# Attention's query blocks in ascending order, the rwkv output product first, narrower rotary table loads

## The chip, the cores and the metric

The kernel runs on one core of one Trainium2 chip. The metric is device time in microseconds (us) of one execution, taken as the median of several. Engines are named as in the profile: PE (TensorE, matmul), PEld (its weight load), DVE (VectorE), ACT (ScalarE), POOL (GpSimd), SP (SyncE, which issues all DMAs here).

## The reference, cut to what matters

Two transformer-like blocks on 1024 tokens of width 1024, in float32. The change lies in the second one, in its mixer, which adds two branches:

```python
def causal_block_attention(q, k, v, scale):
    """q,k: (B,S,H,Dqk), v: (B,S,H,Dv). Sweeps 128-query blocks over the causal key prefix."""
    S = q.shape[1]
    outs = []
    for blk in range(S // Q_BLOCK):
        q0 = blk * Q_BLOCK
        kend = q0 + Q_BLOCK
        qb = q[:, q0:kend]
        s = jnp.einsum('bqhd,bkhd->bhqk', qb, k[:, :kend]).astype(jnp.float32) * scale
        mask = jnp.arange(kend)[None, :] <= (q0 + jnp.arange(Q_BLOCK))[:, None]
        s = jnp.where(mask, s, jnp.float32(-1e30))
        prob = jax.nn.softmax(s, axis=-1).astype(v.dtype)
        outs.append(jnp.einsum('bhqk,bkhd->bqhd', prob, v[:, :kend]))
    return jnp.concatenate(outs, axis=1)
...
        y_a = mla_branch(z_mla, cos, sin, ...)      # ends in  o @ w_o_mla
        y_b = rwkv7_branch(z_rwkv, ...)             # a recurrence over the tokens, ends in  y @ w_o_rwkv
        gate_a, gate_b = jnp.split(jax.nn.sigmoid(z_gate), 2, axis=-1)
        x = x + (gate_a * y_a + gate_b * y_b) @ w_out[i]
```

Attention has 8 heads, 96 elements for q and k (64 plain, 32 rotated by the rotary tables cos and sin), 64 for v. The rwkv branch is a recurrence with a 64x64 state for each of 8 heads, which the kernel works in 16 chunks of 64 tokens.

## The kernel before, in words

Each engine has its own program, written as generators (`att_tensor`, `att_vector`, `att_scalar`, `scan_tensor`, ...). What stands in these generators is the order in which the engine works; engines wait for one another by semaphores (`wait_ge`), and each works strictly in its own order. A dense float32 product is three passes over operands that were split in a high and a low part (`hi`, `lo`): ACT copies the high part, DVE subtracts to get the low part, and PE multiplies hi*hi, lo*hi and hi*lo.

**q and k (`qkv_*`, L3023 to L3160).** q needs 16 tiles of 512 columns on PE (L3070 to L3072). DVE drains each with two instructions, which read `sin_t` in partitions 96 to 127 (into `rot`) and `cos_t` in partitions 64 to 95 (into `qT`). SP loads both tables whole, 128 partitions of 1024 elements, 512 KB each (L3025, L3026), and behind them the second half of the q weights (L442, 12 small DMAs), the k/v input and more. DVE's first drain waits for both tables. After the second tile ACT and DVE split the second half of the q weights, which PE needs from its ninth tile on. k follows with 16 tiles (L3081 to L3083).

**Attention (L3164 to L3420).** The work is cut in 64 units: one query block `i` (128 queries, `i`+1 key tiles of 128) and one head each, the eight heads of a block in a row. `blocks` sets the order, 7 down to 0. A unit n is: scores (PE L3244 in one or two pieces of up to 512 keys, with the mask added by L3247), maximum (DVE L3372, one per piece), exponential (ACT L3311), transposes of the probabilities (PE L3255, one per key tile), copies of them (DVE L3385 for the first four key tiles, ACT L3323 for the rest), product with v (PE L3274). Scores of unit n stand beside transposes of unit n-2 (`TURN`) and the value product of unit n-3 or so (`WEIGH`). Scores use three PSUM banks in turn. v itself is computed once, at unit 1 (`values`, L3234 to L3236, 8 tiles, drained by DVE and ACT). After each block the sums of the exponentials are inverted, spread (ACT L3332), turned (PE L3283), copied to `o_over`, and DVE multiplies (`scale`) into `oT`.

**The rwkv recurrence between them (`scan_*`, L3423 to L3681).** `pace` runs one step of it after each second stop of attention, that is one per unit, for its first 22 steps; from then on two steps per unit:

- steps 0 to 10: `solve` (L2993 on), the inverse of triangular matrices by 31 updates of two instructions each on `ru` and `solve_tmp`. DVE works one half (three updates per step). POOL works the other half; it starts earlier, during the k products, and runs on its own.
- step 11: DVE turns the result (`ra_turned`, L3647). SP writes it to DRAM and reads it back in another layout with six DMAs (L3046 to L3057).
- steps 12 to 16: nothing (`GAP`), while these DMAs run.
- steps 17 to 21: `ends`, four pairs of PE products (L3491 of `ra_t` and `inv`, then L3483), which wait for the read-back.
- steps 22 to 75: the recurrence. A chunk takes three steps: PE `sx` and `sy`, then `su`, then `ss` and `yu` (L3501), each followed by a DVE instruction that PE's next step waits for (`xs`, `us`, `s_now`). Every fourth chunk starts a normalisation (`norm`, L3524, L3530, L3538), at whose end POOL works two instructions of 2.35 us on `y_wkv`.

So the recurrence begins at unit 22 and ends at unit 48. Units 49 to 63 run without it.

**After attention (`mix2_*`, L3696 on).** Four products of 96 matmuls each with the weights of `wt_o`: blocks 0 and 1 are `w_o_mla` on `oT`, blocks 2 and 3 `w_o_rwkv` on `y_wkv`; then `w_out` (`wt3`). `gated` multiplies each result with its gate. To have the first product ready when attention ends, attention splits `oT` into `o_hi` and `o_lo` (`split`, L3345, first six blocks at once during the units after block 2, then block by block) and the first weights (`split_w`, L3351). `y_wkv` is split in `mix2_*`, under the mla product (L3759). `load_x` (L3709) brings the residual: the upper four tiles lie where `o_hi` lies, so they wait for the mla product.

## Time and profile before

| | us |
|---|---|
| median of 3 runs | 2797.4 (2796.89 to 2797.85) |
| the profiled execution | 2795.52 |
| its span | 2793.7 |
| PE busy in it | 2670.7 (96%) |
| DVE busy | 1814.4 (65%) |
| attention with the recurrence, from first scores to the first output product | 1567.56 to 1852.36, 284.8 |

All positions below are us from the start of the span. The page has a row of PE's granted clock in 40 slices, which is full in 39 of them; a finer cut shows the stretches where it is not.

### The profile page before, as it was taken

To read this page: it belongs to the slowest core of one execution; us is meant where nothing else is said; L and a number is where in the kernel's file an instruction comes from. 1 tells how busy PE (TensorE), PEld (TensorE's weight loads), DVE (VectorE), ACT (ScalarE), POOL (GpSimd) and SP (SyncE) were. 2 spreads that over 40 slices of the span, in tenths; PEclk is the share of its full clock that TensorE was granted. 3 is DMA by queue.
4 is the path that set the end of the run, shared out by engine and by line. 5 is a ranking of instruction groups with operands and counts; after the bars stand their busy time and mean duration, and the time that the engine had idled before them with its cause. 6 is when DMAs were issued, how large, how long until landed. Compare 5 with 4: busy or idle time off the path is not lost.

```text
span 2793.7 us, 37901 instructions
## 1 busy us (share of the span) xinstructions
PE 2670.7 (96%) x15116; PEld 2159.5 (77%) x15116; DVE 1814.4 (65%) x2323; ACT 971.5 (35%) x1338; POOL 392.0 (14%) x344
## 2 busy tenths in 40 slices
PE   7889999999999999999999899889999999999998
PEld 6677888888787878877777667668888887888876
DVE  7995777777657555446554666645499886765454
ACT  5144443333323421025344353332342332433422
POOL 2000122222100000000001602203112221000121
PEclk9999999999999999999999999989999999999999
DMA  5152223233487523245558124334234436986411
GB/s 189 27 134 98 72 88 110 95 109 114 156 311 270 171 82 124 76 141 162 159 155 221 40 62 157 117 128 158 76 113 163 151 143 232 358 318 236 140 46 61
DMA packets 301837, 402.34 MB, mean 144 GB/s; under 512 B 65152, under 2 KB 179712, under 8 KB 299360
## 3 DMA queue, kind: packets, MB, share of 16 engines
q1 hardware_dynamic: 301664, 399.93, 42.6%
q8 instruction: 121, 1.98, 0.3%
q14 instruction: 52, 0.43, 0.0%
HBM read 278.90 MB, written 121.21 MB: 143 GB/s over the span
## 4 chain that ended last, share of the span: by engine, by line
PE 82%; DVE 10%; ACT 3%; issue 2%; DMA 1%; SPq 1%; POOL 0%; DVEq 0%; ACTq 0%; POOLq 0%
PE bank L888 8%; PE bank L891 8%; PE bank L889 8%; PE bank L865 6%; PE bank L866 6%; PE bank L867 6%; PE bank L1947 5%; PE bank L1949 5%; PE bank L1948 5%; PE bank L2541 2%; PE bank L2542 2%; PE bank L2543 2%; PE bank L3244 2%; DVE w_lo L183 1%; DMA w_raw<-f_scratch 1%
## 5 line engine op out<-in xcount | busy, mean ns | idle before, releaser
L888 PE MATMUL bank<-hi,hi 128*128 128x512 f32 x1008 | 392.8, 390 | 2.7 <-ACT kept L2003 1.4
L183 DVE TENSOR_TENSOR w_lo<-w_raw,w_hi 128x2048 fp32r<-128x2048 f32 (+3 forms) x123 | 255.9, 2096 | 164.8 <-ACT w_hi L456 91.9
L1947 PE MATMUL bank<-w_hi,w_hi 128*128 128x512 f32 x756 | 296.8, 393 | 12.2 <-DVE hT L183 4.9
L1948 PE MATMUL bank<-w_lo,w_hi 128*128 128x512 f32 x756 | 296.3, 392 | 0.0
L1949 PE MATMUL bank<-w_hi,w_lo 128*128 128x512 f32 x756 | 296.3, 392 | 0.0
L865 PE MATMUL bank<-op_hi,w_hi 128*128 128x512 f32 x608 | 239.1, 393 | 2.4 <-DVE gates L923 1.5
L866 PE MATMUL bank<-op_lo,w_hi 128*128 128x512 f32 x608 | 237.8, 391 | 0.0
L867 PE MATMUL bank<-op_hi,w_lo 128*128 128x512 f32 x608 | 237.6, 391 | 0.0
L889 PE MATMUL bank<-block_lo,hi 128*128 128x512 f32 x576 | 224.1, 389 | 0.0
L891 PE MATMUL bank<-hi,block_lo 128*128 128x512 f32 x576 | 224.1, 389 | 0.0
L888 PEld LDWEIGHTS bank<-hi,hi 128*128 128x128 f32 x1008 | 189.2, 188 | 43.4 <-ACT kept L2003 2.2
L183 POOL TENSOR_TENSOR sq_sum<-sq_sum,sq 128x1024 f32<-128x1024 f32 (+1 forms) x33 | 69.9, 2119 | 1028.0 <-ACT sq L705 1026.5
L183 POOL TENSOR_TENSOR f_out<-f_out,rs 128x512 f32<-128x512 f32 x78 | 128.9, 1652 | 415.3 <-DVE f_out L183 362.5
L183 DVE TENSOR_TENSOR block_lo<-block,hi 128x512 fp32r<-128x512 f32 (+1 forms) x168 | 133.5, 804 | 82.2 <-ACT hi L556 75.3
L2003 ACT ACTIVATE kept<-bank 128x512 f32<-128x512 f32 x108 | 64.6, 598 | 330.0 <-PE bank L891 329.8
L1947 PEld LDWEIGHTS bank<-w_hi,w_hi 128*128 128x128 f32 x756 | 143.3, 190 | 44.2 <-DVE w_lo L183 6.4
L891 PE MATMUL bank<-hi,sum_lo 128*128 128x512 f32 x432 | 168.1, 389 | 0.0
L889 PE MATMUL bank<-sum_lo,hi 128*128 128x512 f32 x432 | 168.1, 389 | 0.0
L1949 PEld LDWEIGHTS bank<-w_hi,w_lo 128*128 128x128 f32 x756 | 143.2, 189 | 30.0
L1948 PEld LDWEIGHTS bank<-w_lo,w_hi 128*128 128x128 f32 x756 | 143.3, 189 | 29.9
L865 PEld LDWEIGHTS bank<-op_hi,w_hi 128*128 128x128 f32 x608 | 114.9, 189 | 27.5 <-issue 3.4
L867 PEld LDWEIGHTS bank<-op_hi,w_lo 128*128 128x128 f32 x608 | 114.9, 189 | 24.2
(508 smaller groups left out, 5563.1 us busy)
## 6 DMA issues: line engine op xcount, KB each, us to landing
f_scratch<-f_out SPq DMA_DIRECT2D x189, 256.0 KB, 2.0
w_raw<-f_scratch SPq DMA_DIRECT2D x42, 1024.0 KB, 9.6
w_raw<-in_w_ffn_down SPq DMA_DIRECT2D x28, 1024.0 KB, 5.6
record<-record_scratch SPq DMA_DIRECT2D x16, 1024.0 KB, 5.2
block<-in_w_ffn_up SPq DMA_DIRECT2D x16, 1024.0 KB, 5.4
w_raw<-in_w_down SPq DMA_DIRECT2D x14, 1024.0 KB, 5.3
w_raw<-in_w_in SPq DMA_DIRECT2D x13, 1024.0 KB, 6.3
block<-in_w_gate SPq DMA_DIRECT2D x11, 1024.0 KB, 5.2
```

Of the source, the lines that this page charges most:

```text
L183: return e.tensor_tensor(out, x, y, op)
L865: t.matmul(ps[:], hi[:, k, wc], x[0][:, k, xc], start=n == 0, stop=False)
L866: t.matmul(ps[:], hi[:, k, wc], x[1][:, (k + turn) % KD, xc], start=False, stop=False)
L867: last = t.matmul(ps[:], lo[:, k, wc], x[0][:, k, xc], start=False, stop=n == kt - 1)
L888: t.matmul(ps[:], w.hi(q, n)[:, j, :], x.hi(i, n)[:, j, :], start=start, stop=False, skip_group_check=more)
L889: t.matmul(ps[:], w.hi(q, n)[:, j, :], x.part(i, n, lo=1)[:, j, :], start=False, stop=False, skip_group_check=more)
L891: last = t.matmul(ps[:], w.part(q, n, lo=1)[:, j, :], x.hi(i, n)[:, j, :], start=False, stop=end, skip_group_check=more)
L1947: t.matmul(ps[:], ws[0][:, j, wc], xs[0][:, j, :], start=start, stop=False, skip_group_check=more)
L1948: t.matmul(ps[:], ws[0][:, j, wc], xs[1][:, j, :], start=False, stop=False, skip_group_check=more)
L1949: last = t.matmul(ps[:], ws[1][:, j, wc], xs[0][:, j, :], start=False, stop=stop, skip_group_check=more)
L2003: s.activation(F.kept[n // 2][:], psum.tile(F.name, "x", q)[:], ACT.Copy).then_inc(*A.up("kept", q, n))
L2541: t.matmul(ps[:], hi[:, k, :], op[0][:, k, hs(half)], start=k == 0, stop=False)
```

## The change

Three edits. `blocks` becomes ascending, so attention goes from one key tile to eight. `wt_o` holds `w_o_rwkv` in its blocks 0 and 1 and `w_o_mla` in 2 and 3; `split` now splits `y_wkv` into `yr_hi`, `yr_lo` in the last units of attention, after the recurrence; `oT` is split in `mix2_*` under the rwkv product; the gates come in the other order, and the upper residual tiles are loaded behind the last of the four products. The rotary tables are loaded only in the 32 partitions that are read.

```diff
-    wt_o = Weights(nc, "w_o", mem.w_o, [wblock(a[n][0], 0, 4, i * 512, 512) for n in ("w_o_mla_2", "w_o_rwkv_2")
+    wt_o = Weights(nc, "w_o", mem.w_o, [wblock(a[n][0], 0, 4, i * 512, 512) for n in ("w_o_rwkv_2", "w_o_mla_2")
                                         for i in range(2)])
...
-        q.dma_start(cos_t[:], rope_dram[0]).then_inc(*d_rt_in.up(by=16))
-        q.dma_start(sin_t[:], rope_dram[1]).then_inc(*d_rt_in.up(by=16))
+        q.dma_start(cos_t[64:96, :], rope_dram[0, 64:96]).then_inc(*d_rt_in.up(by=16))
+        q.dma_start(sin_t[96:128, :], rope_dram[1, 96:128]).then_inc(*d_rt_in.up(by=16))
...
-    blocks = tuple(reversed(range(SJ)))
+    blocks = tuple(range(SJ))
...
-    def attention(softmax, values, turn, weigh, over, spread, turn_over, scale, split, split_w):
+    def attention(softmax, values, turn, weigh, over, spread, turn_over, scale, split, split_w, behind=0):
...
-            done, left = divmod(n - WEIGH - 1 - NH, NH)
-            if done == SPLIT_FIRST and left < 4:
-                split(done, slice(blocks[done] * P, L), left)
-            elif SPLIT_FIRST < done < SJ and left == 0:
-                split(done, slice(blocks[done] * P, (blocks[done] + 1) * P), slice(0, 4))
-            elif done == SPLIT_FIRST and left >= 4:
-                split_w(left - 4)
+            step = n - WEIGH - 1 - NH * (SPLIT_FIRST + 1) - behind
+            if 0 <= step < 4:
+                split_w(step)
+            elif 4 <= step < 8:
+                split(step - 4)
...
-        def split(b, cols, k):
-            s.wait_ge(*V.of("o", blocks[b]))
-            s.activation(mem.o_hi[:, k, cols], oT[:, k, cols], ACT.Copy).then_inc(*A.up("o hi", b, str(k)))
+        def split(k):
+            if k == 0:
+                after(s, Sn, So)
+            s.activation(yr[0][:, k, :], y_wkv[:, k, :], ACT.Copy).then_inc(*A.up("yr hi", k))
...
-        q.wait_ge(*wt_o.used(1))
-        for i in range(4, KD):
-            load_x(i)
...
         for b in range(4):
             wt3.load_at(q, b)
+            if b == 0:
+                q.wait_ge(*wt_o.used(3))
+                for i in range(4, KD):
+                    load_x(i)
...
-        for w, (x, name, ready) in enumerate(((o_, "mla", lambda k: Sa.V.of("o lo", SJ - 1)),
-                                              (yr, "rwkv out", lambda k: Sy.V.of("yr lo", k)))):
+        for w, (x, name, ready) in enumerate(((yr, "rwkv out", lambda k: Sa.V.of("yr lo", k)),
+                                              (o_, "mla", lambda k: Sy.V.of("o lo", k)))):
...
-        wt_o.split_hi(s, 1)
-        after(s, Sn, So)
         for k in range(4):
-            s.activation(yr[0][:, k, :], y_wkv[:, k, :], ACT.Copy).then_inc(*A.up("yr hi", k))
-        wt_o.split_hi(s, 2)
+            s.activation(o_[0][:, k, :], oT[:, k, :], ACT.Copy).then_inc(*A.up("o hi", k))
+        for b in (1, 2):
+            wt_o.split_hi(s, b)
```

Where instructions stand now. First DVE, behind the copies of v, where the solve goes on. Before, between two of its steps stand the maximum of a unit of block 7 in two pieces, their combination, and a copy of four key tiles:

```order
L183 TENSOR_TENSOR ru_266<-ru_266,solve_tmp_270 128x6x26
L3372 TENSOR_REDUCE stat_320<-bank 128x1 x2
L183 TENSOR_TENSOR stat_320<-stat_320 128x1
L3385 COPY probT_305<-bank 128x512
L183 TENSOR_TENSOR solve_tmp_270<-ru_266,nu_265 128x175
```

The same place in the changed kernel, with a unit of block 0:

```order
L183 TENSOR_TENSOR ru_266<-ru_266,solve_tmp_270 128x6x26
L3372 TENSOR_REDUCE stat_320<-bank 128x1
L3385 COPY probT_305<-bank 128x128
L183 TENSOR_TENSOR solve_tmp_270<-ru_266,nu_265 128x175
```

The solve's instructions are the same; what stands between them is one key tile in place of eight.

Second PE, at unit 17, where the first product of `ends` (L3491) stands. Before, the unit has six key tiles and the transposes of a unit of block 6 before it:

```order
L3244 MATMUL bank<-kT_263,qT_262 128x512
L3244 MATMUL bank<-kT_263,qT_262 128x256
L3247 MATMUL bank<-causal_315,ident_r_316 128x128
L3255 MATMUL bank<-ident_49,prob_297 128x128 x7
...
L3491 MATMUL bank<-ra_t_267,inv_264 32x32 x32
```

In the changed kernel the unit has three key tiles, and the transposes before it are of block 1 (the lines of attention are one lower):

```order
L3243 MATMUL bank<-kT_263,qT_262 128x384
L3246 MATMUL bank<-causal_315,ident_r_316 128x128
L3254 MATMUL bank<-ident_49,prob_297 128x128 x2
L3491 MATMUL bank<-ra_t_267,inv_264 32x32 x32
```

Third PE, at the end of attention. Before, the last unit has one key tile, and the product that follows reads `o_hi`, made of the last unit's result:

```order
L3255 MATMUL bank<-ident_49,prob_297 128x128
L3283 MATMUL bank<-ident_49,o_spread_300 128x128 x4
L3274 MATMUL bank<-probT_307,v_tok_291 64x128
L3274 MATMUL bank<-probT_308,v_tok_291 64x128
L865 MATMUL bank<-o_hi_330,w_hi_335 128x512
```

Now the last unit has eight key tiles (16 value matmuls), and the product reads `yr_hi`, which the recurrence left:

```order
L3273 MATMUL bank<-probT_307,v_tok_291 64x128
L3273 MATMUL bank<-probT_308,v_tok_291 64x128
L865 MATMUL bank<-yr_hi_328,w_hi_335 128x512
```

On POOL nothing moves.

## Rows read from the trace of the kernel before

**Rows 1.** The page: busy time by engine, and the chain that ended last.

```profile
PE 2670.7 (96%) x15116; PEld 2159.5 (77%) x15116; DVE 1814.4 (65%) x2323; ACT 971.5 (35%) x1338; POOL 392.0 (14%) x344
...
PE 82%; DVE 10%; ACT 3%; issue 2%; DMA 1%; SPq 1%; POOL 0%; DVEq 0%; ACTq 0%; POOLq 0%
```

**Rows 2.** Busy time in stretches of attention, from unit starts; columns as in its header.

```profile
core 0: us, PE busy (x) PEld busy (x) DVE busy (x) ACT busy (x) POOL busy (x), PEclk, DMA share, GB/s
1567.56:1588.66 21.10, 17.67 (x58) 12.49 (x59) 10.57 (x20) 4.53 (x8) 18.19 (x34) 0.84 0.00 1
1588.66:1634.18 45.52, 39.47 (x264) 24.08 (x263) 39.17 (x99) 21.49 (x57) 0.00 (x0) 1.00 0.00 1
1634.18:1653.24 19.06, 19.06 (x158) 13.57 (x158) 11.85 (x27) 8.96 (x27) 0.00 (x0) 1.00 0.89 221
1653.24:1675.84 22.60, 21.34 (x613) 17.42 (x613) 13.01 (x26) 12.29 (x34) 1.35 (x2) 1.00 0.02 4
1675.84:1685.64 9.80, 9.80 (x158) 7.79 (x158) 6.28 (x15) 3.81 (x12) 1.20 (x2) 1.00 0.34 110
1685.64:1731.17 45.53, 41.99 (x622) 32.21 (x618) 30.28 (x72) 15.58 (x46) 9.50 (x11) 1.00 0.49 163
1731.17:1773.25 42.08, 38.32 (x597) 29.14 (x594) 26.15 (x56) 11.47 (x24) 13.42 (x15) 1.00 0.46 151
1773.25:1812.33 39.08, 35.64 (x482) 27.23 (x479) 23.80 (x52) 12.16 (x24) 10.03 (x10) 0.96 0.33 110
1812.33:1831.69 19.36, 12.87 (x109) 10.05 (x108) 12.96 (x29) 10.22 (x25) 4.71 (x2) 1.00 0.17 55
1831.69:1852.36 20.67, 13.24 (x65) 9.14 (x64) 10.76 (x29) 9.42 (x27) 0.00 (x0) 0.52 0.00 0
1852.36:1856.30 3.94, 3.94 (x10) 3.11 (x11) 0.00 (x0) 0.00 (x0) 0.00 (x0) 0.51 0.74 218
```

**Rows 3.** DVE's solve instructions alone, from the last v copy to the solve's end.

```profile
1588.10:1634.18 46.08, 19.91 (x56) 1.00 0.00 1
```

**Rows 4.** Timeline of DVE: a solve instruction beside POOL, and its twin without it.

```profile
1575.54 0.75 DVE L183 TENSOR_TENSOR ru<-ru,solve_tmp 128x87 f32<-128x87 f32 x1
...
1625.08 0.25 DVE L183 TENSOR_TENSOR ru<-ru,solve_tmp 128x87 f32<-128x87 f32 x1
```

**Rows 5.** Timeline of DVE: the copy of a unit of one key tile.

```profile
1842.58 0.28 DVE L3385 COPY probT<-bank 128x128 f32<-128x128 f32 x1
```

**Rows 6.** Timeline of POOL: its half of the solve.

```profile
1578.33 0.63 POOL L183 TENSOR_TENSOR ru<-ru,solve_tmp 128x220 f32<-128x220 f32 x1
...
1588.07 0.27 POOL L183 TENSOR_TENSOR ru<-ru,solve_tmp 128x31 f32<-128x31 f32 x1
```

**Rows 7.** Timeline of SP, first and last DMA behind the solve.

```profile
1634.18 0.32 SPq L3046 DMA_DIRECT2D r_scratch<-ru  x1
...
1645.85 1.55 SPq L3057 DMA_DIRECT2D inv<-r_scratch  x1
```

**Rows 8.** Line L3057: its DMAs' time to landing.

```profile
DMA to landing us min/median/max: 4.4/4.7/5.1
```

**Rows 9.** What PE waited for in the recurrence, the largest.

```profile
PE bank L3501 <- DVE xs L183: 4.2, 3, 1.8
```

**Rows 10.** Timelines of ACT and DVE in the q products.

```profile
1519.56 1.49 ACT L456 ACTIVATE w_hi<-w_raw 128x1536 fp32r<-128x1536 f32 x1 [2.17 <-DMA w_raw<-in_w_uq]
1521.08 1.76 DVE L183 TENSOR_TENSOR w_lo<-w_raw,w_hi 128x1536 fp32r<-128x1536 f32 x1 [3.63 <-ACT w_hi L456]
```

**Rows 11.** Timeline of SP at the cosine table; the sine table follows at 1506.49.

```profile
1504.88 1.57 SPq L3025 DMA_DIRECT2D cos_t<-rope_scratch  x1
```

**Rows 12.** Stretches while the tables move, columns as in rows 2.

```profile
1505.00:1514.00 9.00, 7.98 (x36) 6.25 (x35) 1.23 (x1) 0.79 (x2) 0.00 (x0) 1.00 1.04 331
...
1507.00:1508.00 1.00, 1.00 (x6) 0.79 (x5) 0.00 (x0) 0.41 (x1) 0.00 (x0) 1.00 1.10 374
```

**Rows 13.** Line L3034, the loads of kT, 32 partitions each, time to landing.

```profile
DMA to landing us min/median/max: 5.2/5.8/6.7
```

More of the change, by code:

```diff
@@ L3175, in build @@
     SPLIT_FIRST = 5
+    yr = mem.yr_hi, mem.yr_lo
     def keys_of(i, odd):
@@ L3408, in scale, with split @@
             psum.drained(V, "values", i)
-        def split(b, cols, k):
-            v.wait_ge(*A.of("o hi", b, str(k)))
-            tt(v, mem.o_lo[:, k, cols], oT[:, k, cols], mem.o_hi[:, k, cols], ALU.subtract).then_inc(*V.up("o lo", b))
+        def split(k):
+            v.wait_ge(*A.of("yr hi", k))
+            tt(v, yr[1][:, k, :], y_wkv[:, k, :], yr[0][:, k, :], ALU.subtract).then_inc(*V.up("yr lo", k))
         def split_w(k):
@@ L3417, in split_w @@
             tt(v, lo, raw, hi, ALU.subtract).then_inc(*wt_o.lo_done.up(*((0,) if k == 3 else ())))
-        yield from attention(softmax, values, turn, idle, over, idle, idle, scale, split, split_w)
+        yield from attention(softmax, values, turn, idle, over, idle, idle, scale, split, split_w, 1)
     s_now, us, s_dec, xs, y_wkv = mem.s_now, mem.us, mem.s_dec, mem.xs, mem.y_wkv
@@ L3683, in pace @@
             yield
-    o_, yr, mixed = (mem.o_hi, mem.o_lo), (mem.yr_hi, mem.yr_lo), mem.mixed
+    o_, mixed = (mem.o_hi, mem.o_lo), mem.mixed
     tiles16 = [(i, half) for i in range(KD) for half in range(2)]
-    gated16 = [(w, i, half) for w in range(2) for i, half in tiles16]
+    gated16 = [(w, i, half) for w in (1, 0) for i, half in tiles16]
     nm_f = Norm("norm_ffn_2", Sy, mem.sq_f, mem.acc_f, Sy.G)
@@ L3793, in mix2_vector @@
         for n, (i, half) in enumerate(tiles16):
-            gated(n, mixed[:, i, hs(half)], "mla")
+            gated(n, mixed[:, i, hs(half)], "rwkv out")
             if n == 1:
                 for k in range(4):
-                    v.wait_ge(*A.of("yr hi", k))
-                    tt(v, yr[1][:, k, :], y_wkv[:, k, :], yr[0][:, k, :], ALU.subtract).then_inc(*V.up("yr lo", k))
+                    v.wait_ge(*A.of("o hi", k))
+                    tt(v, o_[1][:, k, :], oT[:, k, :], o_[0][:, k, :], ALU.subtract).then_inc(*V.up("o lo", k))
             if n == 8:
@@ L3806, in mix2_vector @@
             g = mem.gate_in[n % NG][:]
-            gated(n, g, "rwkv out")
+            gated(n, g, "mla")
             v.wait_ge(*V.last())
```

## The prediction

> **What bounds the kernel now.** The page says PE: 96% busy, and 82% of the chain that ended last [rows 1]. The change neither adds nor removes a matmul, so I asked one question only: how much time does PE lose in the stretch that changes, and how much will it lose then? Lost is the time in which it is idle, and half of what it works at half clock. The view for this is the busy time by stretches, cut at the starts of units [rows 2]. The stretch from the first scores (1567.56) to 1856.30 is 288.7 us, and PE loses in it:
>
> - first two units and v: 21.10 - 17.67 = 3.4 idle, and with a mean clock of 0.84 another 0.16 x 17.67 = 2.8. Together 6.3.
> - the solve: 45.52 - 39.47 = 6.1. Here DVE is busy 39.17 of 45.52. It works the solve and two-piece maxima.
> - the read-back behind the solve (1634.18 on): nothing, long units cover it.
> - `ends`: 1.3.
> - the recurrence, units 22 to 47: 0.0 in the two units of block 5, 3.5 in block 4, 3.8 in block 3, 3.4 + 1.4 (clock 0.96) in block 2. Together 12.2.
> - units of blocks 1 and 0 and the drain: 6.5 + 7.4 idle, and 0.48 x 13.24 = 6.4 by the clock of 0.52. Together 20.3.
> - the first 3.9 us of the output product at 0.51: 1.9.
>
> The sum is 48.0 lost, so 240.7 us are work at full clock, and this amount stays.
>
> **The change, part by part: ascending blocks.** The recurrence's steps stay tied to unit numbers. So the solve now runs beside blocks 0 and 1, and the time without recurrence goes to blocks 6 and 7.
>
> *Start.* Units 0 and 1 have one piece each, so the wait of unit 1 for a score bank goes, and v follows at once at full clock. v ends at about 1579.2, and DVE has copied its last tile at 1578.6. Lost: 0.3.
>
> *Solve.* DVE paces it, since every unit's maximum and copy stand behind a solve step. Its 56 instructions from there on are 19.9 us [rows 3], with the gaps between them 21.0. Between them a unit of block 0 needs a maximum and a copy of 0.28 us each, overlapping by 0.08, so 0.5 us instead of about 2.0 [rows 5]; ten units, four of them with wider maxima, make 5.7, and the inversion and scaling of block 0 0.9. ra_turned is 1.0 and I allow 0.5 for waits. New is that DVE starts these steps while POOL still works its half: POOL is only at its 220-element update at 1578.3 and ends at 1588.3 [rows 6]. Where both worked, DVE's 87-element instruction took 0.75 instead of 0.25 [rows 4]. Others were delayed less or not at all; I call it 0.45 for one that is delayed. The bounds are none delayed (0 us) and 35 delayed by 0.45 (15.8 us), if the two halves push each other back. I take 11 delayed, 5.0 us: beyond POOL's 10 us it has nothing to collide with, and not each of its instructions meets one of POOL's. DVE is done at 1578.6 + 21.0 + 5.7 + 0.9 + 1.0 + 0.5 + 5.0 = 1612.7, against 1634.2 before.
>
> *Read-back.* From the first DMA at 1634.18 to the last one's landing at 1645.85 + 5.1 is 16.8 us [rows 7, 8]. Before, PE had 19.06 us of units to cover it. Now it has five short ones, and waits: `ends` begins at 1612.7 + 16.8 = 1629.5. From the end of v that is 50.3 us. PE has work of 18 us at full clock in it. A unit of block 6 is worth 3.45 us (5.5 of them fill the 19.06), one of block 0 0.83 (13.24 busy x 0.52 is 6.9, less 1.1 for two turned sums, by seven units) [rows 2]. So a key tile adds 0.43, and the eight units of block 0, eight of block 1 at 1.26 and the first scores of block 2 make 18. At half clock this is 36 us, still less than 50, so the clock costs nothing more here. Lost: 32.3, against 6.1 before. This is the price of the change.
>
> *Clock at ends.* PE comes to `ends` after a long sparse stretch, and will be at 1.2 GHz as it was at 1852 [rows 2]. There it took 3.9 us of full work to return, 1.9 lost. I take 2.0, with bounds 0 and 4.
>
> *Recurrence.* It runs beside blocks 2 (two units), 3, 4, 5 and 6 (one) instead of 5, 4, 3, 2. PE's waits there are for DVE's part of the chain [rows 9]. By block, the losses were 0, 3.5, 3.8 and 4.8. I take 3.8 and 3.5 for blocks 3 and 4 again, 2.8 for block 5, where a normalisation now falls, 0.6 for the rest and 0.5 in `ends`: 11.2, against 13.5 before. Bounds are 5 and 14.
>
> *Last 15 units.* Units of block 6 ran without a lost us between 1634.18 and 1653.24, with DVE at 11.85 of 19.06 and ACT at 8.96. The splits that are put there (0.7 us or 1.2 us of DVE per unit, 0.6 or 1.0 of ACT) fit beside units of 3.45 and, one key tile more, 3.9. Lost: 0. Were this cover gone, eight splits would cost up to 8.
>
> **Output product from the rwkv half.** It waits for no split of the last block, only for its four PSUM banks, one of which holds the last values. I take 2.5 for the drain of the last unit and this bank, and no low clock behind it, since the last units keep PE full. Bounds are 1 and 5. That replaces 20.3 + 1.9. In `mix2` ACT splits `oT` while PE has 41 us of rwkv product; the later x loads have two blocks of `w_out` products before they are read. Both cost nothing; without that cover they would cost 5 us each.
>
> The sum of the part: 0.3 + 32.3 + 2.0 + 11.2 + 0 + 2.5 = 48.3 lost against 48.0. **Net +0.3.** What is won at the end is paid in the solve.
>
> **Rotary tables.** DVE's drains wait for the tables, but the step that holds q is the second half of the weights, which SP issues behind them and ACT splits at 1519.56 on landing [rows 10]. The DMA engines are full from the tables' issue on (share 1.04) [rows 11, 12]. The change takes 0.79 of 1.05 MB out, and in a full microsecond 374 GB/s were moved: 0.79 / 0.374 = 2.1 us. DVE runs without a gap from there to the k weights, so 2.0 us arrive at attention's start. Bounds are 0 (the issue itself, 1.57 us for one table, does not shrink, and the small loads land as late) and 3. I take **-2.0**.
>
> Loads of 32 partitions and 128 KB stand in the trace as those of kT, eight in a row, which took 5.2 to 6.7 us to land among other loads [rows 13]; 512 KB are not told apart from them there. 
>
> **The rivals.** *A. Long units cover the recurrence.* In block 5 PE lost nothing, in the row of 9.80 us [rows 2]. If that holds for blocks 4 to 6, the 11.2 shrink to 4.7 and the result is 2789.3. For it: waits of under 2 us, and more PE work per step. Against it: the normalisation was not yet running in that row. *B. The solve on two engines at once.* If more than 27 DVE instructions are delayed by 0.45, 12.2 us instead of 5.0, it is slower by over 0.2%; at 35 it is 2795.8 + 10.8 = 2806.6. For it: [rows 4]. Against it: POOL's half ends soon, and nothing collides afterwards. *C. The clock stays at 1.2 GHz* through `ends`: 16 us of work at half cost 14 more than I took for it, 2810. Against it is the return after 3.9 us. *D. The tables save nothing*: 2797.8.
>
> **How the numbers follow.** The profiled execution has a span of 2793.7 and a time of 2795.5; the median is 2797.4, 3.7 above the span. With -1.7 the span becomes 2792.0, and the time 2795.7; I say 2795.8. Chances: my forecast 0.52, A 0.25, B 0.13, C 0.05, D 0.05. 0.2% of 2797.4 is 5.6 us, about what a measurement of this kernel can tell from no change: faster by more is A, 0.25; the same is the forecast and D, 0.57; slower is B and C, 0.18. The range from 2788.0 to 2804.5 holds the forecast with the bounds of drain, clock and recurrence, A, and B up to 33 delayed instructions.
>
> **What the changed profile would show.** Right: PE idle for about 30 us between 1580 and 1628 with the clock at half; DVE full there; ra_turned at about 1611; the first L3491 at about 1627; PE full in the last 15 units; no half clock behind attention; the second-half q weights split at about 1517.5. Wrong: ra_turned after 1619 (B), clock still at half 8 us after L3491 (C), under 6 us of PE idle time in the recurrence (A). I am wrong altogether if PE has waits in the last 15 units.

## The result, and the profile after

The changed kernel takes **2808.9 us** (2807.8 to 2813.0 in 4 runs) against 2797.3 (2796.9 to 2797.9 in 4): ratio 1.0046, 95% interval 1.0032 to 1.0060. It is 11.6 us slower, where I had said 2795.8 with a range up to 2804.5. The profiled execution has a span of 2807.8, 14.1 above that of before.

The page's first line, which answers to [rows 1]:

```profile
PE 2678.2 (95%) x15116; PEld 2167.7 (77%) x15116; DVE 1818.1 (65%) x2321; ACT 971.4 (35%) x1336; POOL 392.3 (14%) x344
```

PE is "busy" for 7.5 us more with the same 15116 instructions: the same matmuls take longer, and the stretches below show that it is at a lower clock. They are those of attention, cut at the first scores, the end of v, the first L3491, units 22, 24, 32, 40, 48, 51 (each at its mask matmul, L3246, up to 1.3 us behind its first score) and the first output product; columns as in [rows 2]:

```profile
1565.60:1577.00 11.40, 11.40 (x53) 9.56 (x54) 7.49 (x15) 3.54 (x6) 10.15 (x17) 1.00 0.01 1
1577.00:1623.00 46.00, 22.28 (x118) 15.79 (x117) 32.61 (x92) 11.07 (x38) 8.20 (x18) 0.66 0.32 71
1623.00:1649.06 26.06, 24.11 (x563) 19.45 (x563) 10.32 (x17) 7.99 (x17) 0.00 (x0) 0.63 0.11 39
1649.06:1658.41 9.35, 9.20 (x138) 7.36 (x137) 5.00 (x11) 1.34 (x4) 1.34 (x2) 0.77 0.34 114
1658.41:1698.88 40.47, 38.19 (x563) 28.67 (x561) 25.58 (x54) 11.23 (x22) 8.62 (x10) 0.96 0.56 182
1698.88:1746.58 47.70, 42.41 (x617) 32.59 (x616) 30.43 (x71) 14.92 (x44) 15.13 (x17) 0.96 0.40 135
1746.58:1795.34 48.76, 45.37 (x548) 34.12 (x547) 29.99 (x67) 19.46 (x49) 9.05 (x9) 0.97 0.26 88
1795.34:1809.86 14.52, 11.75 (x84) 7.74 (x83) 10.25 (x22) 7.23 (x18) 4.70 (x2) 1.00 0.18 64
1809.86:1867.35 57.49, 53.82 (x436) 36.88 (x435) 36.76 (x69) 33.35 (x80) 0.00 (x0) 1.00 0.01 3
```

The third row is the result in one line. `ends` and the four units beside it keep PE busy for 24.1 of 26.1 us, at a mean clock of 0.63. Before, this stretch ran at 1.00.

To compare with the prediction I split PE's loss in idle time and time lost to the clock. The second is busy time x (1 - clock), added up over windows of one us, because the mean of a long stretch weighs idle time too.

| stretch of the changed kernel | predicted lost | measured idle | measured by the clock |
|---|---|---|---|
| start and v | 0.3 | 0 | 0 |
| solve and read-back, to the first L3491 | 32.3 | 23.7 | 6.6 |
| `ends`, to unit 22 | 2.5 | 1.9 | 9.4 |
| recurrence, units 22 to 48 | 10.7 | 11.1 | 7.2 |
| units 49 to 63 and the drain | 2.5 | 6.4 | 0 |
| sum | 48.3 | 43.2 | 23.2 |

The same count for before gives 35.4 idle and 12.8 by the clock, the 1.9 behind attention among them. So the change costs 7.8 us of idle time and 10.4 of clock. From the first scores to the first output product it is 301.7 us instead of 284.8; 1.9 of this come back behind, so 15.0. The table's 18.2 are 3 more: the count takes every instruction at half clock for twice as long, but PE's busy time grew by 7.5 us only, not by 10.4.

### The profile page after: what moved, and what is told of

It reads as the page before. It is cut to its first block, busy times and chain, and to the rows that moved or that the text cites. A ratio compares the mean times of both kernels' runs of the same rounds, so it can differ in the third digit from the quotient of the medians.

```text
span 2807.8 us, 37902 instructions
## 1 busy us (share of the span) xinstructions
PE 2678.2 (95%) x15116; PEld 2167.7 (77%) x15116; DVE 1818.1 (65%) x2321; ACT 971.4 (35%) x1336; POOL 392.3 (14%) x344
## 4 chain that ended last, share of the span: by engine, by line
PE 82%; DVE 10%; ACT 3%; issue 2%; DMA 2%; SPq 1%; POOL 0%; DVEq 0%; ACTq 0%; POOLq 0%
PE bank L889 8%; PE bank L891 8%; PE bank L888 8%; PE bank L865 6%; PE bank L866 6%; PE bank L867 6%; PE bank L1947 5%; PE bank L1948 5%; PE bank L1949 5%; PE bank L3243 2%; PE bank L2541 2%; PE bank L2542 2%; PE bank L2543 2%; DVE w_lo L183 1%; PE bank L3273 1%
## 5 line engine op out<-in xcount | busy, mean ns | idle before, releaser
L183 DVE TENSOR_TENSOR w_lo<-w_raw,w_hi 128x2048 fp32r<-128x2048 f32 (+3 forms) x123 | 255.8, 2095 | 162.2 <-ACT w_hi L456 93.7
L1947 PE MATMUL bank<-w_hi,w_hi 128*128 128x512 f32 x756 | 296.5, 392 | 12.2 <-DVE hT L183 4.9
L183 POOL TENSOR_TENSOR sq_sum<-sq_sum,sq 128x1024 f32<-128x1024 f32 (+1 forms) x33 | 69.9, 2119 | 1024.9 <-ACT sq L705 1023.4
L183 POOL TENSOR_TENSOR f_out<-f_out,rs 128x512 f32<-128x512 f32 x78 | 128.9, 1652 | 418.5 <-DVE f_out L183 362.5
L183 DVE TENSOR_TENSOR block_lo<-block,hi 128x512 fp32r<-128x512 f32 (+1 forms) x168 | 133.4, 804 | 82.6 <-ACT hi L556 75.3
```

The costliest lines, as they stand in the source:

```text
L183: return e.tensor_tensor(out, x, y, op)
L1947: t.matmul(ps[:], ws[0][:, j, wc], xs[0][:, j, :], start=start, stop=False, skip_group_check=more)
```

## The experiments

For each kernel stands the length of attention in its trace, from the first scores to the first output product. It is one execution of each, but the finer ruler: the whole time carries some 5 us that stages ahead of attention add or not from one execution to the next. The ratio is the one to the kernel before, run on the same chip, with its 95% interval.

| kernel | median us | ratio (interval) | attention us |
|---|---|---|---|
| before | 2797.3 | 1 | 284.8 |
| changed | 2808.9 | 1.0046 (1.0032 to 1.0060) | 301.7 |
| e1 descending | 2791.4 | 0.9985 (0.9976 to 0.9995) | 280.2 |
| e2 tables only | 2795.7 | 0.9995 (0.9986 to 1.0004) | 284.9 |
| e3 7,6,0,1,2,3,4,5 | 2799.9 | 1.0015 (1.0006 to 1.0025) | 286.1 |
| e4 fill before `ends` | 2806.0 | 1.0041 (1.0025 to 1.0056) | 298.3 |
| e5 wide fill through | 2807.9 | 1.0037 (1.0024 to 1.0050) | 298.5 |
| e6 7,6,5,0,1,2,3,4 | 2795.3 | 0.9993 (0.9983 to 1.0003) | 284.2 |
| e7 0,1,5,2,3,4,6,7 | 2804.1 | 1.0026 (1.0017 to 1.0036) | 295.2 |
| e8 GAP 9 | 2797.1 | 1.0001 (0.9991 to 1.0011) | 289.8 |
| e9 small fill through | 2806.7 | 1.0035 (1.0023 to 1.0047) | 298.5 |
| e10 7,6,5,4,3,0,1,2 | 2794.6 | 0.9991 (0.9982 to 1.0001) | 283.8 |
| e11 7,6,5,4,3,1,0,2 | 2792.1 | 0.9985 (0.9976 to 0.9995) | 281.7 |
| e12 e1 + fill at k | 2792.5 | 0.9982 (0.9973 to 0.9991) | 281.5 |
| e13 e12 + fill in the tail | 2789.5 | 0.9972 (0.9961 to 0.9982) | 280.0 |

**Which part costs.** The first experiment undoes the order alone:

```diff
-    blocks = tuple(range(SJ))
+    blocks = tuple(reversed(range(SJ)))
```

> The changed kernel with its query blocks from the longest to the shortest again; the output product still begins with the rwkv half and the rotary tables stay narrow. Theory 1 (the ascending order alone costs, by half clock through `ends` and the waits around it): without it the kernel is at 2797.3 - 2.0 for the tables - about 1 for the drain, 2794.5, between 2792 and 2797. Rival (putting the rwkv half first, with the splits of y_wkv at units 56 to 59, is what costs, since its splits stand beside the short units too): above 2800.

The second does the tables alone, in the kernel before (the two lines L3025 and L3026 of the diff):

> The kernel before with one change, the rotary tables loaded only where they are read. Theory: 2.0 us less, 2795.3, as the first scores came 2.0 us earlier in the changed kernel. Rival (the 2.0 us are absorbed by a wait later in attention): 2797.3.

The order alone costs: without it the kernel is 0.6% faster, 17 us. At 2791.4 e1 is even a little below the range of its first theory, and its rival (above 2800) is out. The other two parts gain together (e1), and the tables alone can't be told from nothing (e2: ratio 0.9995, from 3.9 us less to 1.1 more). The start of the output product from the rwkv half takes idle time from the tail, 6.9 us in e1 instead of 13.0 from unit 49 on, but not the half clock behind attention, which costs 2.8 us in e1 and 1.9 before.

**Is it the sparse stretch ahead of `ends`?**

```diff
-    blocks = tuple(range(SJ))
+    blocks = (7, 6, 0, 1, 2, 3, 4, 5)
```

> The changed kernel with the blocks in the order 7, 6, 0, 1, 2, 3, 4, 5: the two longest beside the solve and its read-back, the rest ascending. If the loss of the ascending order is the uncovered read-back and the half clock that PE brings out of the sparse stretch, both go: PE loses 12.4 us up to the first product of `ends` as in the kernel before, about 5 in `ends`, 20 in the recurrence beside blocks 0 to 3, 3 behind it, 40 in all against 60 in the changed kernel, so 2808.9 - 20 = 2789, between 2782 and 2797. Rival (the 32x32 products beside short units let the clock fall anyway, whatever came before, and the recurrence beside short units waits for its own chain): no faster than 2797.

In e4 the changed kernel gets matmuls that nobody reads, in PE's wait for the read-back:

```diff
+        def fill(j, count, cols):
+            for m in range(count):
+                ps = tile_of(t, "two", "fill", j, m)
+                t.matmul(ps[:, 0:cols], qT[0:QH, 0, 0:P], kT[0:QH, 0, 0:cols], start=True, stop=True)
+
         def ends(j):
+            if j == 0:
+                fill(j, 8, 512)
```

> The changed kernel with eight matmuls of 128x512 on PE that nobody reads, before the first product of `ends`, in PE's wait of 10.4 us for the read-back; each is about 1.1 us at full clock, so they fit into the wait. Theory 1 (half clock brought into `ends` is a part of the loss): the clock is 1.0 at the first L3491, `ends` and the two units behind it take 3 to 6 us less, 2804, between 2802 and 2806.5. Rival a (the waits for the copies on DVE and ACT set the pace of `ends`): 2808.9. Rival b (the clock falls again within `ends` in the same place as without the filling): at most 3 us less.

Both expectations were half right. e3 reaches `ends` at full clock behind long units, and loses it there beside units of block 0, behind a wait of 1.47 us for the multiplication into `oT`: 6.6 us by the clock up to unit 24. In time its rival was right, 2799.9 where the theory asked for 2797 at most. e4 reaches `ends` at full clock as well, and falls at 1638. Its 2806.0 lies in the range of its theory and of rival b alike. Its attention is 3.5 us shorter than the changed kernel's. So what PE brings along is the smaller part; it falls again within `ends`. Where this begins is seen in the changed kernel's stretches of 2 us:

```profile
1626.00:1628.00 2.00, 2.00 (x9) 1.44 (x8) 1.11 (x2) 0.67 (x2) 0.00 (x0) 0.50 0.06 16
1628.00:1630.00 2.00, 2.00 (x57) 1.60 (x58) 0.00 (x0) 0.60 (x1) 0.00 (x0) 0.65 0.00 0
1630.00:1632.00 2.00, 2.00 (x95) 1.72 (x87) 0.61 (x1) 0.59 (x1) 0.00 (x0) 1.00 0.00 0
1632.00:1634.00 2.00, 1.74 (x83) 1.47 (x83) 1.97 (x5) 0.70 (x2) 0.00 (x0) 1.00 0.00 0
1634.00:1636.00 2.00, 0.83 (x57) 0.72 (x46) 0.31 (x1) 0.56 (x2) 0.00 (x0) 1.00 0.03 8
1636.00:1638.00 2.00, 1.53 (x12) 1.13 (x11) 1.02 (x2) 1.03 (x2) 0.00 (x0) 0.55 0.00 0
1638.00:1640.00 2.00, 2.00 (x13) 1.40 (x13) 1.46 (x3) 0.82 (x3) 0.00 (x0) 0.50 0.04 8
...
1650.00:1652.00 2.00, 2.00 (x31) 1.67 (x31) 1.34 (x3) 0.67 (x2) 0.00 (x0) 0.50 0.88 317
1652.00:1654.00 2.00, 2.00 (x34) 1.71 (x32) 0.59 (x2) 0.00 (x0) 0.00 (x0) 0.68 0.52 199
```

The clock (third value from the right) is back some 6 us behind the first L3491. Then PE is idle for 0.26 and 1.64 us, and falls to half at 1636. It stays there to 1653.3, though it is busy without a gap from 1636.47 on. The timeline of PE at the two holes, and the same place in e4:

```profile
1632.84 1.10 PE L3483 MATMUL bank<-inv,z_t 32*32 32x32 f32 x58 [0.26 <-DVE inv L3586]
...
1636.47 0.43 PE L3491 MATMUL bank<-ra_t,inv 32*32 32x32 f32 x9 [1.64 <-issue]
```

```profile
1636.63 0.57 PE L3498 MATMUL bank<-ra_t,inv 32*32 32x32 f32 x24 [1.89 <-issue]
```

The long hole stands inside a group of 64 products of 32x32, before the 56th of them in the changed kernel and the 41st in e4, and has no releaser in the profile. One thing stands beside it in the list of DMAs, a transfer of 16 KB in a queue for instructions. From 1634 to 1636.5 it is the only one of the changed kernel:

```profile
q8 instruction: 1, 0.02, 2.3%
```

It landed at 1635.17, and PE went on 1.3 us later. In e4 such a transfer landed at 1635.40, and PE went on 1.2 us later. Each attention has some 26 such transfers, nearly all without a hole, so this may be instructions that came too late, but no run tests it.

While PE stays at half it is busy. The stays in the changed kernel, in e4 and in e3:

```profile
1636.47:1653.29 16.82, 16.82 (x271) 13.36 (x272) 7.60 (x13) 4.95 (x11) 0.00 (x0) 0.50 0.20 65
```

```profile
1638.47:1652.12 13.65, 13.65 (x254) 11.20 (x256) 6.14 (x12) 3.78 (x9) 0.00 (x0) 0.50 0.25 76
```

```profile
1665.27:1678.92 13.65, 13.22 (x232) 11.68 (x225) 6.03 (x15) 3.14 (x9) 1.35 (x2) 0.50 0.25 80
```

**What holds the clock in `ends`?** `ends` has five steps, and `fill` stands at the head of a step. e5 adds to e4 one product of 96x256 at the head of each of the last four, so in four places and not in eight as its expectation and that of e9 say. e9 has twelve of 32x32 in its place. e7 puts longer units there, and e8 four units more ahead of it, with the splits moved by four units too:

```diff
+            else:
+                fill(j, 1, 256)
```

> The changed kernel with the eight idle matmuls before `ends` and one more of 128x256 before each of the eight products of `ends`, some 0.5 us each at full clock, 4 us in all. Theory 1 (PE is too sparse in `ends` and so falls to half clock there; in the run with the eight alone it fell again behind the second unit): the clock stays at 1.0 to unit 24, the stage costs 4 us for the filling and gives back up to 9, 2801 to 2805. Rival (the fall comes from the 32x32 products themselves, whatever dense work lies between them): clock as before, 2807 to 2811.

```diff
+            else:
+                ps = tile_of(t, "two", "small", j)
+                for m in range(12):
+                    t.matmul(ps[0:32, m * 32:m * 32 + 32], qT[0:32, 0, 0:32], kT[0:32, 0, 0:32], start=True, stop=True)
```

> As the filling through `ends` (eight matmuls of 128x512 before it, then one before each of its eight products), but what stands before each product is twelve matmuls of 32x32 in place of one of 96x256. That run lost 3.1 us to the clock in `ends`, the run with the eight alone 4.9 + 2.0 and a gap of 1.9 us in which PE waited for nothing named. Theory A (PE needs work of any kind, close together, to hold the clock): as with the wide filling, clock loss about 3 us. Theory B (small products keep the clock down, or their many instructions starve PE's sequencer): the gap is there again, or the clock stays at half for over 10 us, loss of 6 us or more. Time 2806 by A, 2809 to 2812 by B.

```diff
-    blocks = tuple(range(SJ))
+    blocks = (0, 1, 5, 2, 3, 4, 6, 7)
```

> Blocks in the order 0, 1, 5, 2, 3, 4, 6, 7: the changed kernel with units of block 5 (2.9 us of PE work, against 1.7) beside `ends`. PE comes to `ends` at half clock as in the changed kernel. Theory 1 (it is the short units beside `ends` that keep PE sparse): the clock is back within 6 us and stays, `ends` and the two units behind it lose 4 us instead of 13, 2800, between 2797 and 2803. Rival (the 32x32 products let it fall whatever lies beside them, once PE arrives at half clock): 2806 to 2811.

```diff
-    GN_STEPS, GAP = 6, 5
+    GN_STEPS, GAP = 6, 9
```

> The changed kernel with four units more between the solve and `ends` (GAP = 9 instead of 5, the splits four units later). PE waits 10.4 us for the read-back in the changed kernel; four units of block 2 hold 7 us of work at full clock. Theory (the uncovered read-back is lost time that other work can fill): the wait shrinks to 4 us or less and the kernel to 2802, between 2799 and 2805. Rival (what is won there is lost at the other end, where the last units of the recurrence and the splits come together, or by the clock): 2807 to 2811.

The stretches of `ends` and of the two units behind it, in the order e4, e5, e9, e7, e8 (in e4 and e5 the first stretch also holds 1.2 and 1.3 us of the wait ahead of the first product):

```profile
1624.30:1648.20 23.90, 20.24 (x562) 16.66 (x563) 10.04 (x17) 7.89 (x17) 0.00 (x0) 0.80 0.17 51
1648.20:1657.40 9.20, 9.05 (x138) 7.21 (x137) 5.00 (x11) 1.34 (x4) 1.35 (x2) 0.79 0.37 116
```

```profile
1623.50:1646.34 22.84, 21.02 (x571) 16.46 (x571) 9.61 (x17) 7.75 (x17) 0.00 (x0) 0.85 0.17 52
1646.34:1653.87 7.53, 7.38 (x138) 5.92 (x137) 5.28 (x12) 1.59 (x5) 1.35 (x2) 1.00 0.41 141
```

```profile
1627.30:1650.96 23.66, 22.94 (x658) 19.04 (x659) 9.79 (x17) 7.75 (x17) 0.00 (x0) 0.78 0.13 46
1650.96:1658.41 7.45, 7.30 (x138) 5.84 (x137) 5.25 (x12) 1.60 (x5) 1.35 (x2) 1.00 0.45 143
```

```profile
1626.60:1651.52 24.92, 23.94 (x596) 18.97 (x597) 13.12 (x25) 11.23 (x29) 0.00 (x0) 0.88 0.11 41
1651.52:1660.64 9.12, 9.12 (x158) 7.48 (x157) 6.05 (x15) 3.02 (x10) 1.35 (x2) 1.00 0.38 120
```

```profile
1623.20:1642.63 19.43, 18.91 (x562) 15.10 (x563) 9.45 (x17) 7.29 (x16) 0.00 (x0) 0.84 0.15 53
1642.63:1651.34 8.71, 8.43 (x144) 6.48 (x143) 6.14 (x13) 3.00 (x7) 1.35 (x2) 1.00 0.36 123
```

| both stretches | changed | e4 | e5 | e9 | e7 | e8 |
|---|---|---|---|---|---|---|
| us by the clock | 11.5 | 6.8 | 3.1 | 5.0 | 2.9 | 3.0 |
| longest hole without a releaser, us | 1.64 | 1.89 | none | none | none | none |

With more work in `ends` the long hole and the long stay at half are both gone, whether it is wide filling, filling of the same small kind, or units with more key tiles. In e5, e7 and e8 the 3 us that are left are those of one stay, which ends some 6 us behind the first product of `ends`. So products of 32x32 do not by themselves keep the clock down. That the hole sets off the stay is likely, not shown: it came and went together with the sparse work around it. e9 was between its two theories, with 5.0 us where one asked for 3 and the other for 6 or more; it fell once more in `ends`, for 3.4 us, but has no hole without a releaser and no long stay, so the first is nearer. The filling itself gains little (e4, e5 and e9 have the same attention within 0.3 us), since its own work comes on top; e5's 2807.9 is the time of its rival, while its clock is that of its theory. e7 has the clock of its first theory too, but at 2804.1 it gained less than that had asked for. What gains is real work in that place. e8, at 2797.1 better than its theory's 2799 to 2805, has an attention 12.0 us shorter than the changed kernel's: four more units of block 2 fill the read-back, where 17.3 us are idle instead of 23.7 between v and the first L3491, and the clock holds in `ends`. Of the 16 us won up to there, 4 are given back later. This is the rest of the answer. The steps of the recurrence are tied to unit numbers, and the ascending order leaves them where they were while the units beside them shrink: beside the solve one key tile instead of eight, beside `ends` three instead of six.

**Are short units better elsewhere?**

> Blocks in the order 7, 6, 5, 0, 1, 2, 3, 4. Up to the second unit of the recurrence it is the descending kernel (2791.4), so the read-back is covered and `ends` lies beside units of block 5 at full clock; the short blocks lie beside the recurrence and nothing short is left behind it. Theory 1: `ends` keeps clock 1.0; behind the recurrence 4 us are lost instead of the 16 of the descending kernel; the recurrence beside blocks 0 to 2 loses up to 7 more. 2782, between 2778 and 2790. Rival (short units beside the recurrence's 64x64 products let the clock fall as they did beside the 32x32 ones): block 0 at clock 0.6, above 2792.

> Blocks in the order 7, 6, 5, 4, 3, 0, 1, 2, with all else as in the changed kernel. Up to unit 39 it is the descending kernel (2791.4). Block 0 beside the last chunks of the recurrence loses some 8 us more than block 2 did there (with blocks 0 and 1 beside the recurrence 9.7 and 12.2 were lost), blocks 1 and 2 behind it lose 6 instead of 15, and the output product starts at full clock, 2 us. 2788, between 2785 and 2793. Rival (short blocks beside the recurrence cost as much as behind it): 2792 to 2796.

> Blocks in the order 7, 6, 5, 4, 3, 1, 0, 2. Block 1 stands beside the last chunks of the recurrence, block 0 beside its last normalisations and the splits, block 2 at the end. The short blocks lose what they lose in the descending kernel, 15 us, less 2 to 4 for the output product that starts at full clock and for block 2's units that hold the clock: 2788, between 2785 and 2792. Rival (block 1 beside the recurrence lets the clock fall as blocks 0 and 1 did in their places): 2792 to 2796.

All keep the long units at the solve and `ends`, and only move the short blocks. None beats the descending order with the rwkv half first (280.2). In time the rivals were right for e6 and e10: block 1 beside the recurrence loses 15.6 us in e6 (7.2 by the clock) and block 0 12.4 us in e10 (7.4 by the clock), where the blocks in their places lost 3.8 and 5.1 in e1. Block 0 at the recurrence's start in e6, for which the rival had asked for a clock of 0.6, lost only 3.0. (The 9.7 and 12.2 us in e10's expectation are of stretches of e6 that are not cut at blocks.) e11, at 2792.1, lies on the border between its theory and its rival, and against e1 nothing is won or lost within the intervals.

**Where did the tables' 2 us go, and does filling help the tail?** To the kernel e1 were added eight matmuls ahead of the k products, and then one for each of the last twelve units:

```diff
+        ps = tile_of(t, "six", "fill")
+        for m in range(8):
+            t.matmul(ps[:], c_q[0][:, 0, 0:P], c_q[0][:, 0, hs(0)], start=True, stop=True)
```

> The descending kernel (rwkv half first, narrow tables; 2791.4) with eight matmuls of 128x512 that nobody reads in PE's wait for the k weights, behind the last q product. In every kernel with narrow tables PE waits 3.0 us there instead of 1.4, and 1.7 us are lost to half clock behind it. One matmul starts each 0.23 us, so the eight take 1.8 us of the 3.0. Theory (the weights come 2 us earlier, and the clock takes 1.7 of them back): clock 1.0 through the k products, first scores 60.7 us behind the issue of the cosine table instead of 62.4, time 2789.7. Rival (the clock falls anyway, or the filling delays the k products): 2791.4 or more.

```diff
+            if n > 51:
+                ps = tile_of(t, "two", "tail", n)
+                t.matmul(ps[:, 0:256], qT[0:QH, 0, 0:P], kT[0:QH, 0, 0:256], start=True, stop=True)
```

> The same with one more unread matmul of 96x256 (0.7 us at full clock) behind the scores of each of the last twelve units, the short ones of blocks 1 and 0, in which the descending kernel leaves PE idle for 6.9 us and loses 7.9 us to half clock. Theory (sparse work, not the kind of it, takes the clock away): the clock stays at or near 1.0 there and the product behind attention starts at full clock, 2 us; of the 7.9 up to 5 come back, since the 8.4 us of filling do not all lie in the gaps: 2785, between 2782 and 2789. Rival (DVE and ACT set the pace of the short units, so a faster PE only waits longer): 2788 to 2791.

PE at its first k product, in the kernel before, the changed one and e12:

```profile
1543.96 0.50 PE L3081 MATMUL bank<-ckv_hi,w_hi 128*128 128x512 f32 x1 [1.40 <-DVE w_lo L183]
```

```profile
1540.43 0.62 PE L3081 MATMUL bank<-ckv_hi,w_hi 128*128 128x512 f32 x1 [2.98 <-DVE w_lo L183]
```

```profile
1545.51 0.50 PE L3084 MATMUL bank<-ckv_hi,w_hi 128*128 128x512 f32 x1 [1.19 <-DVE w_lo L183]
```

And the stretches behind it in the changed kernel:

```profile
1540.00:1542.00 2.00, 1.57 (x4) 1.28 (x5) 1.91 (x4) 0.84 (x2) 1.54 (x2) 0.66 0.47 193
1542.00:1544.00 2.00, 2.00 (x6) 1.52 (x6) 1.93 (x3) 1.59 (x3) 1.82 (x2) 0.50 0.01 4
```

PE gets to its wait for the k weights sooner, waits 2.98 us instead of 1.40, and falls to half. Counted from the issue of the cosine table, the weights come 2.1 us sooner and PE 3.7 us. The difference is a fall that the kernel before has in its q products, behind a wait of 2.60 us, and that no kernel with narrow tables has there:

```profile
1524.38 0.47 PE L3070 MATMUL bank<-cq_hi,w_hi 128*128 128x512 f32 x1 [2.60 <-DVE qT L193]
```

```profile
1525.00:1528.50 3.50, 3.50 (x10) 2.79 (x9) 3.35 (x6) 3.00 (x5) 3.16 (x3) 0.52 1.08 310
```

There it cost nothing, since PE had to wait for the k weights all the same. The narrow tables take away that wait and its fall, and so make the one at the k weights long enough for a fall that nothing hides. From its first k product to the first scores PE takes 25.17 us instead of 23.60. The kernels e1 to e11, all with narrow tables, wait 2.97 to 3.02 us there and lose 1.5 to 1.7 us by the clock behind it (e3 3.1). With the wait filled (e12) it takes 23.59, and the first scores come 61.1 us behind the issue of the cosine table; it was 62.5 in e1 and 62.7 before. So the fall is the cause, and filling takes it away. In the whole time this is not seen: e12's median of 2792.5 is not below e1's and lies in the range of its rival, and its attention is 1.3 us longer than e1's, with a second fall of 1.7 us in the recurrence. In e13 the tail from unit 48 and the product behind it, e1 first:

```profile
1810.36:1845.28 34.92, 27.08 (x170) 20.00 (x169) 23.27 (x56) 19.33 (x50) 4.71 (x2) 0.74 0.09 31
1845.28:1849.28 4.00, 4.00 (x10) 3.13 (x11) 0.00 (x0) 3.57 (x4) 0.00 (x0) 0.50 0.83 258
```

```profile
1814.26:1847.60 33.34, 26.05 (x195) 19.33 (x193) 23.11 (x56) 19.03 (x50) 4.71 (x2) 1.00 0.10 33
1847.60:1851.60 4.00, 4.00 (x11) 3.14 (x12) 0.00 (x0) 3.66 (x4) 0.00 (x0) 0.57 0.78 246
```

The filling holds the clock at 1.00 through the short units, 7.9 us by the clock become none, but 6.8 us of filling take their place: 1.6 us shorter. The product behind still runs at half for 3.4 us, which I had not expected; PE waits 1.31 us ahead of it. The whole attention is no more than 0.2 us shorter than e1's, for e13 too has the second fall in the recurrence. e13 is the fastest kernel here, 0.28% below the kernel before (0.18 to 0.39%), but its interval overlaps that of e1, and its 2789.5 lies in the rival's range, just above that of the theory.

## Why the prediction was wrong, point by point

- **Start and v: right.** No idle time, clock 1.00, v done at 1577.
- **Solve: right in kind, smaller.** I took 5.0 us for DVE beside POOL. The 56 instructions of L183 took 22.29 us instead of the 19.91 of [rows 3], one of them the 0.69 of a block's scaling. That is some 2 us, and `ra_turned` ended at 1606.9, where my sum had 1612.7; 2.0 of this is that attention began so much earlier. Rival B is out: POOL's half ends at 1585, and there is nothing to collide with afterwards. By its own price of 0.45 us for a delayed instruction, the upper bound of 2804.5 holds rival B up to some 30 of them, not 33 as the prediction says.
- **Read-back: right.** From the first DMA at 1606.94 to the first L3491 at 1623.05 it is 16.1 us, against 16.8. PE waits 10.4 of them. The two steps together lost 30.3 us against my 32.3.
- **Clock at ends: the step that failed.** I took 2.0 us from the one return in [rows 2], 3.9 us of full work, with a bound of 4. That return was in a dense product of 128x512. In `ends` it took 6 us, and then the clock fell a second time and stayed down for 17 us. That makes 9.4 us by the clock in `ends` and 2.1 in the two units behind it, in place of the 2.0. Rival C had the price (14 us more, 2810 in all) and I gave it 0.05. Its mechanism, that the clock doesn't come back, is not what happened, and its sign (half clock 8 us behind the first L3491) did not show: at 1631 the clock was 1.00. Even so the side on which it lay was the right one, and [rows 2] held a warning that I read only as an entry price: beside the short units of blocks 1 and 0 the clock had stayed at 0.52.
- **Recurrence: idle right, clock not foreseen.** Idle time is 11.1 us against 10.7, so rival A (long units cover it) is out. By the clock 7.2 us were lost instead of the 1.7 of before: the 2.1 above and three times 1.7, each in a different block, where before there was one. I had carried over the idle time of each block and assumed the clock. What sets off these three I can't say: the largest kind of wait is the same as in [rows 9], with 4.4 us against 4.2, and in the 6 us ahead of each fall PE's longest wait was 0.20, 0.47 and 0.62 us. e7 and e8 show such falls as well, in other places.
- **Last 15 units and drain: 6.4 us against 2.5.** 2.8 of it stand around unit 50, where the end of the last normalisation and the end of block 5 meet on DVE; PE waited there for ACT's exponential, itself behind DVE's maximum, and for a copy of DVE (1.5 and 1.3 us). The splits have no part in this, the first of them comes at 1816.75. Another 1.3 us is a wait for a copy of DVE at 1837, while the splits run, and 2.4 are the drain. The output product starts at full clock, as said. On this point, "I am wrong altogether if PE has waits in the last 15 units", the waits were there, but the 3.9 us by which this term was too small are a fifth of the error.
- **Rotary tables: right up to the weights, wrong at attention's start.** The second half of the q weights is split 12.5 us behind the tables' issue instead of 14.7, 2.2 us sooner. In the other kernels with narrow tables it is 1.2 to 2.3 us, around 1.8, against a single trace with wide ones; this decides neither for my 2.1 nor for the 1.4 of the port rule. But the first scores come only 0.6 us sooner by the same ruler, 0 to 0.7 us in the others (e3 1.7 later). The 2.0 us between the two profiles at that place, 1567.56 and 1565.60, would have looked like a perfect hit: 1.4 of them are a tables' issue that was that much earlier (1504.88 and 1503.49), for which the change can do nothing. The step that failed is "DVE runs without a gap from there to the k weights, so 2.0 us arrive at attention's start": the k weights did come 2.1 us sooner, but behind them PE lost 1.6 of it to the clock. Rival D was nearer.

In one sum: `ends` and the two units behind it lost 11.1 us more than I had said, the rest of the recurrence 5.4, the tail 3.9 and the tables 1.4, while start, solve and read-back lost 2.3 less. That is 19.5; less the 3 that half clock did not cost, and the 1.4 by which this execution came to the tables early, 15.1 remain of a span that is 15.8 above the 2792.0 I had given.

The Trainium skill says in "TensorE: Matmul & The Clock Gate", section "HAM oscillation — how this bites in real kernels", that a wait for data between bursts of matmuls sends PE back to half rate, so that the next burst begins slowly. The wait of 2.98 us at the k weights and its filling in e12 agree. It tells of a slow start only; in `ends` the changed kernel stayed at half for 17 us with PE busy for 16.8 of them, and the measurement decides here.

## What to carry to other kernels

When work is put in another order under steps that are tied to positions, count for each stretch not only whether PE has enough work to cover a wait, but also what the clock may cost behind it. The wait of 3.0 us at the k products was followed by 1.7 us lost at half clock, and the hole of 1.6 us in `ends`, with small products and short units behind it, by 8.4. A saving ahead of a wait only makes the wait longer and can set off such a fall. If short pieces can't be avoided, put them where PE does not wait for another engine's chain beside them (block 1 beside the recurrence lost 15.6 us in e6), and move the tied steps (`GAP` here, 12 us) together with the order.

## What the hardware showed that I had not expected

- The clock can stay at 1.2 GHz for 16.8 us while PE is busy without a gap: the changed kernel from 1636.5 to 1653.3, with `ends` products of 32x32 and units of three key tiles; in e4 it was 13.65 us, all busy, and in e3 13.65 us with 13.22 busy. In a dense product it came back after 3.9 us [rows 2]. With more work in `ends` (e5, e7, e8, e9) there was no such stay. The runs don't show what makes it so long.
- Most falls cost the same, 1.7 us, half of 3.4 us at 1.2 GHz: at the k products, and one to four times in the recurrence of every kernel. A wait of 2.97 to 3.02 us came with one at the k products each time (e1 to e11 and the changed kernel), one of 2.60 us at the q products of the kernel before too; with waits of 1.40, 1.19 and 1.17 us at the k products, and of 1.26 us in `ends` beside long units, there was none.
- In a group of 32x32 products PE stood for 1.64 us (changed) and 1.89 us (e4) with no releaser that the profile shows, in the same group. With more work between the groups (e5, e7, e8, e9) it was not there, but e12 and e13, whose units there are long, have such a hole of 0.65 and 0.94 us and kept their clock. All four ended 1.2 to 1.6 us behind the landing of a 16 KB transfer for instructions. The cause stays open.
- The start of attention moved by up to 5 us between executions with the same code ahead of it (first scores from 1565.1 to 1570.3 in the kernels with narrow tables). A stage's gain is read from the two ends of the stage, not from its time of day.
